# One core, streaming trunk layer with 32 experts: the last expert's rows added from chip memory by a selection product, row gathers issued during that expert, the 32-token tile laid over 128 partitions

## What was changed

- The last expert (number 31, `NL = 31`) leaves the loop and runs at the very end, after any further blocks. Its output goes to no table. ScalarE copies it to chip memory, and a product with `selT` (64 rows by 288 tokens, each entry the token's gate where that row belongs to it) adds it to the token sums in PSUM. Rows of the table that stood for this expert are zero: tokens of it gather from a row of zeros (`ZROW`).
- `all_stored` waits for the stores of 31 experts and for the first half of the last expert's down product, so the gathers are issued while that product runs. Turns of the accumulator are put between the last expert's products.
- The 32-token tile is held as 32 tokens by 4 quarters of 512 columns on 128 partitions (`y_q`); its sums over a token are put together with a small product (`fold_quarters`). The order of the final VectorE work changes; in tile 0 both choices are added ahead of PSUM's sum.
- `ln2` gain and bias in quarters come by 8 more loads of 32x512 ahead of the last experts' weights. VectorE's routing gets some ten small operations to build `last_sel` and the indices, four more for the row table, and six that build `fold_quarters` before the first norm; TensorE and VectorE get the turn and copy of `last_sel` inside expert 0, whose down product waits for them.

```diff
+        NL = NE - 1
...
         y_fin = e_ring[:, NT:2 * NT, :]
+        last_sel = xT[:, 9:11, :].rearrange("p k t -> p (k t)")[:, 0:NT * P].rearrange("p (t n) -> p t n", t=NT)
+        selT = rows[:, 2, 0:T]
+        ln2_q = w_ring[:, 1, DH2:D].rearrange("p (i n) -> p i n", i=2)
+        y_q = e_ring[:, 2:NT * 2:3, 0:512]
...
+            for i, v in enumerate((ln2_g, ln2_b)):
+                for q in range(4):
+                    sp.dma_start(ln2_q[32 * q:32 * q + 32, i, :], v[0, q * 512:(q + 1) * 512].partition_broadcast(32)).then_inc(gb2_landed, 16)
...
+                expert_load(i + NL, e)
+
+            count = further_blocks(sp, further)
+            expert_load(count + NL, NL)
+            for t in range(2):
                 sp.wait_ge(fin_b, t + 1)
-                sp.dma_start(y_dst[t], y_fin[0:m, t, :]).then_inc(y_stored, 16)
-            sp.wait_ge(y_stored, 16 * NT)
+                sp.dma_start(y_dst[t], e_ring[:, t, :]).then_inc(y_stored, 16)
+            sp.wait_ge(fin_b, NT)
+            for q in range(2):
+                sp.dma_start(y_sample[0, :, q * 512:(q + 1) * 512], y_q[32 * q:32 * q + 32, 1, :]).then_inc(y_stored, 16)
+            sp.wait_ge(y_stored, 16 * 6)
 
...
-            for t, (_, m) in enumerate(TT):
+            for t in range(2):
                 for k in range(2):
-                    pool.indirect_dma_start(e_ring[0:m, k * NT + t, :], None, ys_dram[:, :],
-                                            bass.IndirectOffsetOnAxis(ap=idx[0:m, 2 + k, t:t + 1], axis=0)).then_inc((y1_gathered, y2_gathered)[k][t], 16)
-            for t, (_, m) in enumerate(TT):
+                    pool.indirect_dma_start(e_ring[:, k * NT + t, :], None, ys_dram[:, :],
+                                            bass.IndirectOffsetOnAxis(ap=idx[:, 2 + k, t:t + 1], axis=0)).then_inc((y1_gathered, y2_gathered)[k][t], 16)
+            pool.wait_ge(last_sel_copied, 2)
+            for k in range(2):
+                pool.indirect_dma_start(y_q[:, k, :], None, ys_quarters[:, :],
+                                        bass.IndirectOffsetOnAxis(ap=idx_q[:, k:k + 1], axis=0)).then_inc((y1_gathered, y2_gathered)[k][2], 16)
+            for t in range(NT):
                 pool.wait_ge(fin_var, t + 1)
-                pool.tensor_tensor(rstd[0:m, t:t + 1], var_eps[0:m, t:t + 1], neg_half[0:m, :], ALU.pow).then_inc(fin_rstd, 1)
+                v, r = (var_eps[:, t:t + 1], rstd[:, t:t + 1]) if t < 2 else (var_q, rstd_q)
+                pool.tensor_tensor(r, v, neg_half[:, :], ALU.pow).then_inc(fin_rstd, 1)
...
+            with act.Fori(PLE_END, NL) as b:
                 expert(b, False)
-            count = further_blocks(act, lambda i: expert(i + NE, False, further=True))
-            act.wait_ge(ye_stored, count * 32 + NE * 32)
-            act.wait_ge(xe_landed, count * 32 + (NE + 1) * 32)
+            count = further_blocks(act, lambda i: expert(i + NL, False, further=True))
+
+            act.wait_ge(ew_used, count * NEW + (NL * NEW + NGU))
+            act.activation(sig_exp[:], bank[:, 0, 0:FH], ACT.Sigmoid).then_inc(gsig_ready, 1)
+            act.wait_ge(ye_stored, count * 32 + NL * 32)
+            act.wait_ge(xe_landed, count * 32 + NE * 32)
+            act.wait_ge(ew_used, count * NEW + (NL * NEW + NEW - 1))
             copy(all_stored_mark[:], zero_col[0:1, 0:1]).then_inc(all_stored, 1)
-            for t, (_, m) in enumerate(TT):
+            act.wait_ge(ew_used, count * NEW + (NL * NEW + NEW))
+            copy(y_exp, bank[:, 1:3, :].rearrange("p b n -> p (b n)")).then_inc(ye_act, 1)
+            for t in range(2):
                 act.wait_ge(fin_nm, t + 1)
-                act.activation(e_ring[0:m, t, :], y_fin[0:m, t, :], ACT.Square, bias=neg_mean[0:m, t:t + 1],
-                               accum_out=row_sq[0:m, t:t + 1]).then_inc(fin_sq, 1)
+                act.activation(e_ring[:, 2 * NT + t, :], y_fin[:, t, :], ACT.Square, bias=neg_mean[:, t:t + 1],
+                               accum_out=row_sq[:, t:t + 1]).then_inc(fin_sq, 1)
+            act.wait_ge(fin_nm, NT)
+            act.activation(sq_q, y_q[:, 1, :], ACT.Square, bias=nm_q, accum_out=sqsum_q).then_inc(fin_sq, 1)
+            act.wait_ge(fin_b, NT)
+            for q in range(2, 4):
+                act.dma_start(y_sample[0, :, q * 512:(q + 1) * 512], y_q[32 * q:32 * q + 32, 1, :]).then_inc(y_stored, 16)
...
+                if first:
+                    pe.wait_ge(last_sel_copied, 2)
+                else:
+                    pe.wait_ge(ye_act, b)
+                    pe.wait_ge(ye_dve, b)
+                down(b, 3)
+
+            def last_sel_turn():
+
+                pe.wait_ge(last_sel_ready, 1)
+                pe.matmul(bank[:, 3, 0:4], fold_quarters[0:TS, :], small_in[:], start=True, stop=True)
+                for t, (t0, m) in enumerate(TT):
+                    mm = pe.transpose(bank[:, 4, t0:t0 + m], last_sel[0:m, t, :], ident[0:m, 0:m])
+                mm.then_inc(last_sel_turned, 1)
...
+            def tile_banks(t):
+                return (4, 0, 4)[t]
+
+            def acc_rows(t, quarters):
+
+                t0, m = TT[t]
+                for q in quarters:
+                    for j in range(4):
+                        mm = pe.matmul(bank[:, tile_banks(t) + q, j * P:(j + 1) * P], accT[:, 4 * q + j, t0:t0 + m], ident[:],
+                                       start=(j == 0), stop=False, skip_group_check=True)
+                return mm
+
+            def from_last(t):
+
+                t0, m = TT[t]
+                for n in range(2):
+                    for h in range(2):
+                        mm = pe.matmul(bank[:, tile_banks(t) + 2 * h + n, :], selT[h * B:(h + 1) * B, t0:t0 + m],
+                                       y_exp[h * B:(h + 1) * B, n * 512:(n + 1) * 512], start=False, stop=True, skip_group_check=True)
+                return mm
+
+            b = count + NL
+            gate_up(b)
             pe.wait_ge(ple_done, PLE_BLOCKS)
+            pe.wait_ge(ye_act, b)
+            pe.wait_ge(ye_dve, b)
+            acc_rows(0, range(4))
+            hid_turn(b)
+            acc_rows(1, (3,))
+            down(b, 1)
+            acc_rows(1, (0,))
+            pe.wait_ge(ye_act, b + 1)
+            from_last(0).then_inc(fin_nat, 1)
+            acc_rows(1, (1, 2))
+            from_last(1)
+            pe.wait_ge(diag_ready, 2)
+            pe.wait_ge(y1_gathered[1], 16)
+            for q in range(4):
+                mm = pe.matmul(bank[:, q, :], gate1_diag[:, 1, :], e_ring[:, 1, q * 512:(q + 1) * 512],
+                               start=False, stop=True, skip_group_check=True)
+            mm.then_inc(fin_nat, 1)
+            pe.wait_ge(fin_sum, 1)
+            for j in range(4):
                 for q in range(4):
+                    pe.matmul(bank[32 * q:32 * q + 32, 4, j * P:(j + 1) * P], accT[:, 4 * q + j, TP:T], ident[:],
+                              start=(j == 0), stop=False, skip_group_check=True)
+            for n in range(2):
+                for h in range(2):
+                    q = 2 * h + n
+                    pe.matmul(bank[32 * q:32 * q + 32, 4, :], selT[h * B:(h + 1) * B, TP:T],
+                              y_exp[h * B:(h + 1) * B, n * 512:(n + 1) * 512], start=False, stop=False, skip_group_check=True)
+            pe.wait_ge(y1_gathered[2], 16)
+            pe.matmul(bank[:, 4, :], gate1_diag[:, 0, :], y_q[:, 0, :], start=False, stop=True, skip_group_check=True).then_inc(fin_nat, 1)
+            pe.wait_ge(fin_part, 1)
+            pe.matmul(bank[:, 5, 0:1], fold_quarters[:], part_q, start=True, stop=True).then_inc(fin_half, 1)
+            pe.wait_ge(fin_sq, NT)
+            pe.matmul(bank[:, 6, 0:1], fold_quarters[:], sqsum_q, start=True, stop=True).then_inc(fin_half, 1)
...
+            own(dve.tensor_scalar(gate_last[:, 0, :], rank[:, :, NL], float(B), float(ZROW), ALU.is_lt, ALU.mult))
+            own.wait()
+            own(dve.scalar_tensor_tensor(out=place[:, :, NL], in0=rank[:, :, NL], scalar=float(B), in1=place[:, :, NL], op0=ALU.is_ge, op1=ALU.mult))
+            own.wait()
+            own(dve.tensor_tensor(place[:, :, NL], place[:, :, NL], gate_last[:, 0, :], ALU.add))
             own.wait()
             sum_picked(2, pick1)
             sum_picked(3, pick2)
             dve.tensor_copy(idx[:, 2:4, :], sums[:, 2:4, :]).then_inc(idx_ready, 1)
+            own(dve.tensor_tensor(gate_last[:, 0, :], gate1[:], pick1[:, :, NL], ALU.mult))
+            own(dve.tensor_tensor(gate_last[:, 1, :], gate2[:], pick2[:, :, NL], ALU.mult))
+            own(dve.tensor_copy(small_in[:, 0:1], gate1[0:TS, 2:3]))
+            own(dve.tensor_copy(small_in[:, 1:2], gate2[0:TS, 2:3]))
+            own(dve.tensor_copy(small_in[:, 2:4], sums[0:TS, 2:4, 2]))
+            own.wait()
+            own(dve.tensor_tensor(gate_last[:, 0, :], gate_last[:, 0, :], gate_last[:, 1, :], ALU.add))
+            own.wait()
+            for t, (_, m) in enumerate(TT):
```

(142 more changed lines are left out.)

54 lines of the change are left out of this document (24 added, 30 removed).

## The computation

```python
h = layer_norm(ALPHA * x + merged @ w_out, ln1_g, ln1_b)
# hier_moe(h): two experts for each token
hid = silu(xi @ w_gate[e]) * (xi @ w_up[e]);  yb = hid @ w_down[e]
y = zeros((T + 1, D)).at[slot_tok].add(yb * slot_gate[:, None])
# and the end of the layer
ple = sigmoid(h @ w_ple_gate) * (p[i] @ w_ple_proj)
x_new = layer_norm(ALPHA * h + moe + ple, ln2_g, ln2_b)
```

## Baseline

| | before |
|---|---|
| time, median of 3 (lowest to highest) | 1701.26 us (1698.42 to 1701.41) |
| profiled execution: its time, its span | 1701.27 us, 1699.5 us |
| mean granted TensorE clock | 0.961 |
| TensorE matmul busy | 1513.2 us (89%) |
| VectorE, ScalarE, GpSimd busy | 572.1, 141.1, 225.8 us |
| device memory traffic | 520.04 MB, mean 306 GB/s |
| DMA busy share, last 25 of 40 slices of the span | 0.9, except 0.7 and 0.4 in the last two |

### Its profile

The page is one execution under the profiler, slowest core; times in us unless marked ns, Lnnn a source line. Parts: engine busy times, 40 slices in busy tenths (PEclk is TensorE's granted clock), DMA queues, the critical chain, the costliest instruction groups (busy, mean ns, idle before and its releaser), DMA issues.

```text
span 1699.5 us, 22977 instructions
## 1 busy us (share of the span) xinstructions
PE 1513.2 (89%) x8898; PEld 975.0 (57%) x8898; DVE 572.1 (34%) x1024; ACT 141.1 (8%) x296; POOL 225.8 (13%) x368
## 2 busy tenths in 40 slices
PE   8999999999999779999789898788898887889775
PEld 6777777777777546655445465454455454555333
DVE  7899988874210531111111021011112110111115
ACT  3111111113000300000000000000000000000001
POOL 4666666600000010000000000000000000000002
PEclk8999999999999889999999999999999999999997
DMA  7554544533496199999999999999999999999974
GB/s 182 152 139 110 147 120 118 139 98 102 143 303 221 40 346 412 404 416 415 416 400 416 418 404 410 415 414 405 399 417 411 389 417 413 412 407 412 417 271 171
DMA packets 175314, 520.04 MB, mean 306 GB/s; under 512 B 23504, under 2 KB 135248, under 8 KB 147952
## 3 DMA queue, kind: packets, MB, share of 16 engines
q1 hardware_dynamic: 160032, 485.73, 74.4%
q10 hardware_dynamic: 13056, 17.77, 3.3%
q0 software_dynamic: 2128, 15.21, 3.2%
HBM read 496.72 MB, written 21.95 MB: 305 GB/s over the span
## 4 chain that ended last, share of the span: by engine, by line
DMA 42%; PE 42%; DVE 9%; issue 4%; SPq 2%; POOL 1%; ACT 1%; ACTq 0%; DVEq 0%; POOLq 0%
DMA e_ring<-in_w_exp_up_dram 36%; PE bank L1016 12%; PE bank L1393 11%; PE bank L1412 4%; PE bank L1327 4%; DMA e_ring<-in_w_exp_gate_dram 4%; PE bank L1246 2%; PE bank L1176 2%; DVE e_ring L1580 2%; SPq L589 1%; PE bank L1068 1%; PE bank L1060 1%; DVE e_ring L1584 1%; DVE e_ring L1573 1%; DVE e_ring L1625 1%
## 5 line engine op out<-in xcount | busy, mean ns | idle before, releaser
L1393 PE MATMUL bank<-e_ring,xT_exp 128*64 128x256 f32 x4096 | 482.0, 394 | 94.0 <-DMA e_ring<-in_w_exp_gate_dram 60.4
L1393 PEld LDWEIGHTS bank<-e_ring,xT_exp 128*64 128x64 f32 x4096 | 298.5, 142 | 288.0 <-DMA e_ring<-in_w_exp_gate_dram 80.9
L1412 PE MATMUL bank<-e_ring,hidT 128*64 128x512 f32 x1024 | 243.2, 630 | 39.0 <-DVE hidT L1907 39.0
L1016 PE MATMUL bank<-xT,w_ring 128*128 128x288 f32 x1024 | 257.9, 410 | 0.7 <-issue 0.7
L1016 PEld LDWEIGHTS bank<-xT,w_ring 128*128 128x128 f32 x1024 | 193.0, 191 | 56.9 <-issue 5.1
L1902 DVE TENSOR_TENSOR hid<-bank,sig_exp 128x256 f32<-128x256 f32 x32 | 13.6, 425 | 557.3 <-ACT sig_exp L966 557.3
L1412 PEld LDWEIGHTS bank<-e_ring,hidT 128*64 128x64 f32 x1024 | 74.3, 144 | 186.0 <-issue 138.8
L762 POOL DMA_INDIRECT e_ring<-expert_rows_out,idx x6 | 5.6, 926 | 1058.4 <-ACT all_stored_mark L772 1056.9
L1327 PE MATMUL bank<-hT,w_ring 128*128 128x288 f32 (+2 forms) x640 | 137.2, 374 | 0.0
L1327 PEld LDWEIGHTS bank<-hT,w_ring 128*128 128x128 f32 x640 | 111.8, 193 | 20.1 <-issue 0.8
L1913 DVE COPY rows<-bank 128x512 f32<-128x512 f32 x32 | 22.1, 692 | 237.6 <-PE bank L1412 237.6
(11 more groups left out here) (317 smaller groups left out, 1223.3 us busy)
## 6 DMA issues: line engine op xcount, KB each, us to landing
e_ring<-in_w_exp_gate_dram SPq DMA_DIRECT2D x64, 2048.0 KB, 27.3
e_ring<-in_w_exp_up_dram SPq DMA_DIRECT2D x64, 2048.0 KB, 28.1
e_ring<-in_w_exp_down_dram SPq DMA_DIRECT2D x64, 2048.0 KB, 22.2
w_ring<-in_w_in_dram SPq DMA_DIRECT2D x32, 1024.0 KB, 6.2
w_ring<-in_w_out_dram SPq DMA_DIRECT2D x16, 1024.0 KB, 5.9
w_ring<-in_w_ple_gate_dram SPq DMA_DIRECT2D x16, 1024.0 KB, 23.9
expert_rows_out<-hT POOLq DMA_DIRECT2D x3, 1536.0 KB, 9.6
w_ring<-in_ssm_w_glu_dram SPq DMA_DIRECT2D x4, 1024.0 KB, 5.2
```

The source lines that it names most:

```text
L1016: last_mm = pe.matmul(out, weights(k), moving[:, k, :], start=(k == 0), stop=(k == n - 1))
L1393: mm = pe.matmul(gu[h * B:(h + 1) * B, s % 2, :], xT_exp[:, c, s // 2, :], w[:, c, h * FH:(h + 1) * FH], start=(s == 0 and c == 0), stop=( ...
L1412: mm = pe.matmul(bank[h * B:(h + 1) * B, 3 + n, :], hidT[:, c, half, :], e_ring[:, 2 * (NGU + half) + c, h * DH2 + n * 512:h * DH2 + (n + ...
```

## A guess before measuring

Weights pace the experts; the 48 us behind the last piece can shrink. Gathers 8.5 earlier plus 5 for the small tile, less 3 for VectorE and about 1 early: about 10 us, so 1691 us, between 1686 and 1698.

## Timing with the edit

About level: a run takes 0.36% less time than it did.

The changed kernel takes 1697.43 us (median of 20 runs, 1693.51 to 1703.83), the kernel before beside it 1704.14 us (20 runs, 1698.42 to 1709.43). The ratio is 0.9964, with a 95% interval of 0.9953 to 0.9975: 6.1 us faster (4.3 to 8.0). The profiled execution took 1699.04 us, its span is 1697.4 us.

A forecast was written before the change was run, and what follows sets the result against it.

The forecast's parts named there:

- the stream is left alone but for eight small loads, 1.3 us by their bytes: Experts' weight stream: traffic unchanged except eight 64 KB loads, an estimated 1.3 us at some 400 GB/s, included in the 8.5.
- the first gather goes out 8.5 us earlier: Tail: gathers wait only for the down product's first half, so the first goes out at about 1652, 8.5 us earlier.
- VectorE's longer chain costs 3 us: Tail: first tile gets a scaling and an addition more, some 4 us partly under later gathers; 3 us in the sum.
- the 32-token tile on 128 partitions saves 5 us: Last tile: each operation falls from 2.34 us on 32 partitions to 0.65 as 128x512, about 5 us over three.
- the reciprocal root on GpSimd (2.59 us) stays in the last chain: End of the tail: GpSimd's reciprocal root, 2.59 us, was expected to remain in the last chain.
- the routing fits into VectorE's wait for TensorE, and expert 0 delays the stream by up to 1 us: Early part: routing's 2.5 us fits VectorE's 4.19 us idle; turn and copy inside expert 0 may delay the stream 1 us.

## Looking back

### Why the direction was right and the gain smaller than forecast

The main cause: the new tail, from the end of the last expert's gate and up product to the end of the span, is 12.5 us shorter (55.5 to 43.0 us), and 6.3 us of that (135.2 and not 128.9 us from expert 27 to expert 31, between VectorE's first products on their hidden rows) are given back ahead of it, in the weight stream that sets the pace. Two side effects of the change do that. The eight new loads of 64 KB of gain and bias cost 4.2 us, and the load of expert 31's rows, enlarged from 16 rows to 64, costs 2.4 us. With the eight loads moved to a quiet time and the rows sized by their count, the kernel took 1689.28 us, 14.0 us below before (11.4 to 16.7), where the changed kernel is 6.1 us below (4.3 to 8.0).

- Forecast: the stream is left alone but for eight small loads, 1.3 us by their bytes. This step failed, and it is why the gain is 6 us and not 10. While these loads ran, the DMA share stayed at 1 and the rate fell from some 420 to 338 and 310 GB/s; in the trace's record of single packets the weights' packets of 16 KB take 0.61 us in the median alone (1530 to 1536 us) and 0.92 and 0.90 us beside them (1544 to 1548 and 1554 to 1558 us). The two steps of experts concerned took 67.55 us and not 63.35; with only these loads moved they took 63.06 and the kernel was 11.4 us below before. The second transfer was overlooked: a table of block sizes whose last entry is set to the largest size makes a load four times as large. The step concerned took 34.0 us and not 31.6, and 31.63 with only that put back (1692.78 us, 8.9 us below before). The loads of rows are issued by ScalarE and the weights by SyncE. The Trainium skill, "DMA: Bandwidth & Descriptors" (section "Issuing engines are not separate DMA queues"), says that transfers of different issuers run on the same 16 DMA engines and interleave; the trace agrees, by the fall to 310 GB/s while the rows came in. Why small packets and loads of rows slow the weights by more than their bytes was not tested.
- Forecast: the first gather goes out 8.5 us earlier. In the tail it is 6.8 us (9.8 us behind the gate and up product, 16.6 before). The piece that was missed is TensorE's order: the accumulator's turn for tile 0 was put ahead of the hidden rows' turn and takes 3.84 us, so hidden rows that VectorE had finished at 1655.75 were turned only at 1657.9, and another 1.16 us of turns stands between their copy and the down product. That product starts 5.6 us behind the gate and up product, 4.1 us before; no run put the order back. That the gathers count held nearly one to one: with them held back until the last expert's rows had been copied, the first gather came 4.3 us later behind the gate and up product and the tail grew by 4.8 us, of which 1.0 us is a wait for a product of TensorE at a lower granted clock; the kernel took 1702.32 us, no faster than before (ratio 0.9997, 0.9985 to 1.0009).
- Forecast: VectorE's longer chain costs 3 us. It costs 0.2 us. Before, VectorE waited for TensorE's product of gates and first choices, and began its first sum with PSUM 11.3 us behind the first gather. After, it scales and adds in that wait, from 5.7 us on, and begins the sum at 11.5 us.
- Forecast: the 32-token tile on 128 partitions saves 5 us. This held: three operations of 2.34 us became 0.74 to 0.75 us, 4.8 us.
- Forecast: the reciprocal root on GpSimd (2.59 us) stays in the last chain. It stays, but it never cost its length: before, it ran beside a VectorE operation of 2.33 us, and VectorE waited 0.51 us for it; after, it takes 0.55 us with no VectorE operation beside it, and VectorE waits 0.73 us.
- Left out of the forecast: VectorE's order. Before, VectorE stood 1.58 us between the sums of the first two tiles, until TensorE's product for the second was done; after, it multiplies the first tile by its gain in that time. With its other waits VectorE's end chain is 6.7 us shorter (24.6 to 17.9 us), 1.9 us more than the small tile explains. The end of the span in turn comes 3.85 us and not 3.0 behind the last operation.
- Forecast: the routing fits into VectorE's wait for TensorE, and expert 0 delays the stream by up to 1 us. This held: 2.3 to 4.9 us of that wait were left in the five kernels with the added work, and the down product of expert 0 started 0.75 us later behind the turn ahead of it.

In sum: 6.8 for the gathers, 4.8 for the small tile and 1.9 for VectorE's order, less 0.2 and 0.85, are 12.5 us; less 6.3 for the stream and 0.75 early are 5.4 us, and 6.1 (4.3 to 8.0) were measured.

### What to carry to other kernels

In a stretch that a saturated weight stream paces, price each added transfer by what it does to the stream's rate, not by its bytes: here 0.5 MB in small pieces cost 4.2 us, three times its share. Put such loads where the queues are idle, and when a loop's last pass is split off, look at every table and bound that the loop used, since a default for a pass that does not exist can become the size of a real one. Such a default need not be free where it was, either: both kernels load 64 rows for a block 32 that does not exist, the rate falls to 282 and 315 GB/s meanwhile in the kernel before, and the step from expert 30 to 31 takes 33.4 to 33.9 us in every kernel measured, where steps with loads of 16 or 32 rows alone take 31.5 to 31.8. What leaving that load out would give was not tried. Compare kernels by steps between equal events: the same step under the same loads repeats here within some 0.6 us, where the total spreads over 10.

### What the hardware showed that was not expected

Loads of rows lower the stream and stores of rows do not. In the kernel before, a load of 16 rows, issued at 1580.57 us, goes with 319 GB/s from 1584 to 1588 us, and a store of 16 rows, issued at 1591.66 us, with 423 GB/s from 1592 to 1596 us; the weights' packets of 16 KB take 0.82 and 0.61 us in the median of these stretches. In the changed kernel the load of 64 rows, issued at 1588.3 us, goes with 310 and 312 GB/s from 1594 to 1602 us, while the store of 16 rows issued at 1600.0 us falls into the stretch from 1602 us with 424 GB/s, and that of 32 rows issued at 1633.9 us into stretches from 1636 to 1644 us with 419 and 423 GB/s. Both kinds move packets of 4 KB. Why one kind slows the weights and the other does not was not tested.

GpSimd's root of one value for each partition takes 0.55 or 2.6 us. Before, where it began just behind a VectorE operation with both of its inputs in chip memory, it ended 0.43 us after that operation:

```profile
1678.57 2.34 DVE L1966 SCALAR_TENSOR_TENSOR e_ring<-e_ring,neg_mean,w_ring 128x2048 f32<-128x2048 f32 x1
...
1678.74 2.60 POOL L766 TENSOR_TENSOR rstd<-var_eps,neg_half 128x1 f32<-128x1 f32 x1 [11.04 <-DVE var_eps L1965]
```

After, beside a VectorE operation of the same length that takes one input from PSUM, it was short:

```profile
1680.54 2.33 DVE L2116 SCALAR_TENSOR_TENSOR e_ring<-e_ring,gate,bank 128x2048 f32<-128x2048 f32 x1
1680.71 0.57 POOL L803 TENSOR_TENSOR rstd<-var_eps,neg_half 128x1 f32<-128x1 f32 x1 [8.66 <-DVE var_eps L2131]
```

The Trainium skill, "GPSIMD Engine Reference" (section "2. Architecture"), says that GpSimd's read port to chip memory is shared with VectorE; the rows agree, since the root waited only beside an operation with both inputs there. No run tried it by itself.
